# Recomputing the stick-breaking logits inside the accumulation that sums them with the log weights

## The edit

The first product, of keys and queries, is as before, except that block 3 now opens its own accumulation. The second accumulation no longer adds onto the logits that lie in PSUM: it starts with the triangle product, which overwrites them, adds the products with the block of -1, and then computes the key-query product once more and adds it last.

```diff
@@ -749,11 +749,11 @@
-                    for i in range(NT):
-                        ins = mm(bblock(i), F[r0:r0 + 64, BK + c, 128 * i:128 * i + 128],
-                                 F[r0:r0 + 64, BQ + c, 128 * i:NPR], start=i < NT - 1, stop=True,
-                                 skip_group_check=True)
+                    def logits(i, start):
+                        return mm(bblock(i), F[r0:r0 + 64, BK + c, 128 * i:128 * i + 128],
+                                  F[r0:r0 + 64, BQ + c, 128 * i:NPR], start=start, stop=True)
+                    for i in range(NT):
+                        ins = logits(i, True)
                     finish(ins, z_done)
@@ -767,12 +767,11 @@
                     pe.wait_ge(*sp_mask.nth(l, t))
                     for i in range(NT):
+                        mm(bblock(i), kc(C_NTRI), B1[:, OFF[i]:OFF[i] + NPR - 128 * i], start=True, stop=False)
                         for j in range(i + 1, NT):
                             mm(bblock(i, 128 * (j - i)), kc(C_NONE),
-                               B1[:, OFF[j]:OFF[j] + NPR - 128 * j], start=False, stop=False,
-                               skip_group_check=True)
-                        ins = mm(bblock(i), kc(C_NTRI), B1[:, OFF[i]:OFF[i] + NPR - 128 * i], start=False,
-                                 stop=True, skip_group_check=True)
+                               B1[:, OFF[j]:OFF[j] + NPR - 128 * j], start=False, stop=False)
+                        ins = logits(i, False)
                     finish(ins, ac_done)
```

## What the kernel has to compute

```python
def stickbreak_block(q, qpos, k, v):
    bsz, tb = q.shape[0], q.shape[1]
    z = jnp.einsum('bthd,blhd->bhtl', q.astype(f32), k.astype(f32)) * (HEAD_DIM ** -0.5)
    mask = (jnp.arange(k.shape[1])[None, :] < qpos[:, None])[None, None]
    log_keep = jnp.where(mask, jax.nn.log_sigmoid(-z), 0.0)
    after = lax.cumsum(log_keep, axis=3, reverse=True) - log_keep
    a = jnp.where(mask, jnp.exp(jax.nn.log_sigmoid(z) + after), 0.0)
    o = jnp.einsum('bhtl,blhd->bthd', a, v.astype(f32))
    return o.reshape(bsz, tb, B_W).astype(q.dtype)
```

## Where the time went without the edit

| | us |
|---|---|
| median of 3 runs | 2878.25 |
| lowest, highest | 2875.4, 2880.83 |
| profiled execution, its own time | 2880.83 |
| its span in the trace | 2879.1 |
| TensorE matmul busy | 2510.5 (87% of the span) |
| VectorE busy | 1373.1 (48%) |
| ScalarE busy | 961.4 (33%) |
| GpSimd busy | 229.9 (8%) |
| granted TensorE clock, mean | 0.88 |

### One profiled run, no edit

One profiled execution on the slowest core, in us unless ns is written; L12 is line 12 of the kernel. 1 busy time (PEld: TensorE's weight loads), 2 busy tenths in 40 slices (PEclk: granted clock), 3 DMA queues, 4 the chain that ended last, 5 costly groups with the idle time before them and its releaser, 6 DMA issues. The chain is left out here.

```text
span 2879.1 us, 41130 instructions
## 1 busy us (share of the span) xinstructions
PE 2510.5 (87%) x16392; PEld 2142.7 (74%) x16392; DVE 1373.1 (48%) x2125; ACT 961.4 (33%) x1396; POOL 229.9 (8%) x350
## 2 busy tenths in 40 slices
PE   6989587987999889999888994879879997999996
PEld 6659433756999789999885682446669996999895
DVE  3329454356333466663342475444653334666623
ACT  3122423332222345552230224332322223545521
POOL 0004032002000000000000132210020000000000
PEclk9999658677999999999999995676789998999998
DMA  3352100322222212222315420012222221222221
GB/s 149 116 192 85 37 1 1 90 67 66 88 89 88 74 59 90 95 89 81 109 59 157 152 68 31 0 31 82 67 65 88 89 81 59 81 89 96 82 89 59
DMA packets 84178, 229.90 MB, mean 80 GB/s; under 512 B 10386, under 2 KB 27794, under 8 KB 83090
## 3 DMA queue, kind: packets, MB, share of 16 engines
q1 hardware_dynamic: 71426, 204.16, 21.8%
q10 hardware_dynamic: 12560, 23.11, 2.4%
HBM read 216.68 MB, written 10.55 MB: 79 GB/s over the span
## 5 line engine op out<-in xcount | busy, mean ns | idle before, releaser
L439 PE MATMUL PS<-XH,WH 128*128 128x260 f32 x3616 | 750.1, 289 | 57.2 <-DVE XL L1196 35.2
L439 PE MATMUL PS<-XL,WH 128*128 128x260 f32 x3616 | 736.6, 285 | 5.5 <-issue 5.5
L439 PE MATMUL PS<-XH,WL 128*128 128x260 f32 x3616 | 734.6, 285 | 0.0
L1220 DVE TENSOR_TENSOR WL<-R,WH 128x1024 fp32r<-128x1024 f32 x240 | 294.2, 1226 | 856.1 <-ACT WH L914 855.8
L914 ACT ACTIVATE WH<-R 128x1024 fp32r<-128x1024 f32 x270 | 286.0, 1059 | 1020.6 <-PE PS L439 861.1
L439 PEld LDWEIGHTS PS<-XH,WH 128*128 128x128 f32 x3616 | 568.4, 192 | 67.3 <-issue 42.0
L439 PEld LDWEIGHTS PS<-XL,WH 128*128 128x128 f32 x3616 | 565.8, 191 | 5.8 <-issue 5.8
L439 PEld LDWEIGHTS PS<-XH,WL 128*128 128x128 f32 x3616 | 563.8, 191 | 0.0
L439 PE MATMUL PS<-FR,WH 128*128 128x260 f32 x1024 | 187.8, 285 | 0.0
L1199 DVE SCALAR_TENSOR_TENSOR S<-S,V 128x510 f32<-128x510 f32 (+1 forms) x176 | 132.1, 751 | 44.8 <-ACT S L1163 41.7
L439 PEld LDWEIGHTS PS<-FR,WH 128*128 128x128 f32 x1024 | 151.6, 191 | 0.1
(11 more groups left out here) (302 smaller groups left out, 2992.2 us busy)
## 6 DMA issues: line engine op xcount, KB each, us to landing
R<-w_up SPq DMA_DIRECT2D x88, 512.0 KB, 3.3
R<-w_gate SPq DMA_DIRECT2D x64, 512.0 KB, 3.2
R<-w_proj SPq DMA_DIRECT2D x58, 512.0 KB, 3.3
R<-v_c SPq DMA_DIRECT2D x128, 192.0 KB, 2.4
R<-w_down SPq DMA_DIRECT2D x44, 512.0 KB, 3.2
R<-k_c SPq DMA_DIRECT2D x72, 256.0 KB, 3.2
R<-k_c ACTq DMA_DIRECT2D x56, 256.0 KB, 3.7
R<-w_br SPq DMA_DIRECT2D x16, 512.0 KB, 3.3
```

Of the source, the lines that this page charges most:

```text
L439: i = mm(PS[:, bank + a, 0:HALF], p[:, w, k * 128:(k + 1) * 128], x[:, a * HALF:(a + 1) * HALF], start=first and p is WH and x is hi, stop ...
L1220: v_.tensor_tensor(WL[:, half(l, m), :], slot(l, SPLIT[m]), WH[:, half(l, m), :].bitcast(f32), ALU.subtract).then_inc(w_lo.sem, 1)
```

## Forecast, written ahead of the run

TensorE's queue was taken to set the pace at heads 0 and 1: 2 x 2 x 2.2 = 8.8 us, heads 2 and 3 hidden, up to about 1 us back at head 2; net +8 us, 2886 us, range 2880 to 2893.

## Timing with the edit

Run time went up by 0.95%.

| | before | changed |
|---|---|---|
| median, us | 2876.89 (4 runs) | 2906.10 (4 runs) |
| lowest, highest | 2875.4, 2880.83 | 2900.14, 2908.9 |
| span of the profiled execution | 2879.1 | 2897.5 |
| TensorE matmul busy | 2510.5 | 2551.8 |

The medians are 29.2 us apart. Over all seven recorded executions of the changed kernel (mean 2904.8 us) the ratio is 1.0095, 95% interval 1.0078 to 1.0111, which is 22 to 32 us: the kernel became slower. VectorE, ScalarE and GpSimd did the same work (busy 1373.6, 961.6 and 230.7 us after, 1373.1, 961.4 and 229.9 before).

A forecast was written before the change was run, and what follows sets the result against it.

The forecast's parts named there:

- the price of the repeated products: Four key-query products computed again per head, eight passes: estimated at 2.2 us a head, from passes in a full-clock stretch.
- the unchanged matmuls behind them: Cached values and other work behind the repeated products: the sum of +8 us held no added cost for them.
- way to no slowdown: Denser products hold the clock up through the cached values, giving back over 3 us at heads 0 and 1: about 2880 us.
- the dearer branch: Products at heads 0 and 1, or the work displaced behind them, run at half clock: sum near 16 us.
- pay in full: Heads 0 and 1, where VectorE waits for TensorE: 2.2 us each per layer, 8.8 us over both layers.
- hide its cost: Heads 2 and 3: the added products fit in TensorE's idle time of 3.55 and 8.13 us, so cost nothing.
- give back about 1 us over both layers: Head 2: TensorE may keep the higher clock over a shorter gap, shortening logits that took 3.01 us; up to about 1 us.

## Review

### Why the prediction was wrong

The forecast was +8 us, to 2886 us, within 2880 to 2893 us. The kernel took 2906.1 us, 29.2 us more than before. The direction and the place were right. Two steps failed: the price of the repeated products was set too low, and the unchanged matmuls behind them were taken to cost what they cost before.

**The main cause.** The change gives TensorE 1280 more columns of f32 product per head, on the queue that sets the pace of the loop; these have 64 rows and stand one by one between products of 128 rows. Both facts cost time directly, and both push the matmuls behind them out of the full clock. With the repeated products widened to 128 rows, the same columns in the same places, the kernel took 2892.0 us: 14.2 us over the kernel before. The other 14 to 15 us come with the 64 rows. What the rows can do was shown at equal columns: with the products over later key blocks left out, 64-row products in alternation took 2926.9 us, 128-row ones in the same places 2878.9 us, as the kernel before (2880.9 us on that chip). The triangle and ones products in the new order alone took 2879.7 us against 2877.8, no difference.

**The price of the repeated products.** The forecast took 2.2 us per head, from the first key-query products, which run in a row with nothing but 64-row products around them. In their new place the repeated ones added 3.4 us at head 1 (all log-weight products together 7.05 us before, 10.46 us after) and 3.6, 3.0 and 3.2 us at heads 0, 2 and 3. Widened to 128 rows in the same places they added 1.9 us at head 1 (8.94 us), so the columns alone were not priced too low, and the change of row count was not priced at all: at full clock a 64-row product of 384 columns held the queue 0.84 us, a 128-row one in the same place 0.65 us, and the 128-row product behind each was 0.11 us longer too. A duration from a run of equal instructions does not hold what stands at its ends.

**What follows them.** This was the larger miss. The forecast put the work behind the products at no change, or perhaps faster. That work is first the cached values, thin matmuls of 2 to 4 moving columns. The same instructions took 9.1 us instead of 5.5 at head 1, and 9.2 and 9.0 us instead of 5.3 at heads 2 and 3. Their granted clock was 0.58 at head 1, after 0.97 before. The clock rose to full in the products at the same moment as before (about 571 us) and fell to half at the same moment (about 578 us); the stretch was spent on products instead of cached values. Behind them the weighted values and the last two A logits, for which VectorE waits, also lost their full clock (head 1: 3.79 to 4.45 us and 1.1 to 2.1 us). With 128-row products the cached values of head 1 still took 7.7 us, so columns alone do part of this.

Head 0 stands apart: its full stretch came earlier and grew longer (clock 0.83 in the products instead of 0.73), and its cached values took 6.88 us instead of 6.48. With 128-row products they took 5.35 us there and head 0 as a whole only 0.5 us more than before. So the forecast's way to no slowdown, that denser products hold the clock up through the cached values, did occur, at one head and only with 128 rows.

The Trainium skill, TensorE: Matmul & The Clock Gate, Part 1, says that the throttled state is the default and activity releases it. The traces agree as far as the clock came up to 1.00 within the products of head 1, about 571 us. Where 64-row and 128-row products alternated one by one, TensorE is shown busy for 10.88 of 10.88 us too, and the clock stayed at 0.50.

The prediction had named half clock behind the products as the dearer branch, near 16 us, about 2894 us, just beyond its range. Its 16 us are about double the price of the products; the displaced cached values alone cost 3.6 to 3.9 us at heads 1, 2 and 3.

**Which heads pay.** Head 0 and head 1 were to pay in full, and did: 3.7 and 7.6 us in the first layer, where 2.2 each were expected. Head 2 was to hide its cost in 3.55 us of idle time. Products and cached values together grew by 6.9 us, so the idle time was used up, VectorE came to wait 4.08 us for TensorE, and head 2 paid 3.1 us. The two A logits of head 2, which were to give back about 1 us over both layers at a kept full clock, took 2.15 us instead of 3.01, but not by a kept clock: it was at half when they began and rose within them (0.71 over the 2.15 us). The 3.1 us are what is left: 6.9 us of products and cached values and 0.4 us of weighted values, less 3.55 us of idle time and 0.9 us of A logits, make 2.9. Head 3 did hide its cost: idle time 8.13 us before, 0.75 us after, 0.4 us paid. The sum per layer is 3.7 + 7.6 + 3.1 + 0.4 = 14.8 us, twice that the measured 29 us.

**What stays open.** With the repeated 64-row products put together behind the other products of each head, the products and cached values of head 1 shortened by 2.2 us (10.46 to 9.19 and 9.10 to 8.20 us), and yet the kernel took 2906.0 us, as the change. The loop of layer 1 was 1.2 us shorter in the profile, its clock 0.67 against 0.68: most of what the stalls gave back was lost again as full clock, at head 0 for one, where the cached values took 8.79 us instead of 6.88. Which stretch gets the full clock shifts with every such edit, and no run shows what decides it. Nor was it separated whether the stalls at the changes of row count or the mixture of rows itself keeps the clock down in alternation; the busy times cannot tell, as a stall between two products is counted in them as busy.

### What to carry to other kernels

Price an added matmul by what stands around it: here each 64-row product among 128-row ones cost more than in a run of its own kind. Where TensorE's clock goes up and down within a stage, added work can also cost what it takes from the full-clock stretch, and this shows in the unchanged instructions behind it; read the granted clock of the stretch after the change, not only of the one that is changed. Idle time hides added work only if it covers both.

### What the runs showed of the hardware

- Changing between f32 matmuls of 64 and 128 rows cost TensorE about 0.2 us on a 64-row product (0.84 against 0.65 us for 384 columns) and 0.1 us on the 128-row one behind it (0.54 against 0.43 us for 256 columns), at full clock.
- The same number of columns, in alternation of 64 and 128 rows one by one, ran at a granted clock of 0.50 from end to end (10.88 us at head 1); with 128 rows throughout it ran in 7.20 us at 0.61, and with the 64-row products together in 7.16 us at 0.64. The whole kernel took 2926.9, 2878.9 and 2885.7 us.
- Unchanged thin matmuls behind longer products took 9.10 us at a granted clock of 0.58 instead of 5.50 us at 0.97 (head 1); the full clock ended about 1.4 us after they began (576.19 and about 577.6 us), before the change about 5.2 us after (572.64 and about 577.8 us), with TensorE shown busy throughout.
